# GpSimd's subtractions in pieces of 256 elements in a fp32 two-block model on one core

**Profile.** The page is one execution under the profiler, slowest core; times in us unless marked ns, Lnnn a source line. Parts: engine busy times, 40 slices in busy tenths (PEclk is TensorE's granted clock), DMA queues, the critical chain, the costliest instruction groups (busy, mean ns, idle before and its releaser), DMA issues.

```text
span 3298.1 us, 55446 instructions
## 1 busy us (share of the span) xinstructions
PE 3214.3 (97%) x21512; PEld 2911.7 (88%) x21512; DVE 1735.9 (53%) x2634; ACT 1120.2 (34%) x1590; POOL 1451.0 (44%) x661
## 2 busy tenths in 40 slices
PE   8999999999999999999999999999999999999999
PEld 7999988899999999999999887788888776788888
DVE  7363553477563546543662477533235678654434
ACT  4232433322332334332343222332324434243322
POOL 3564542122445654555542122444455442245555
PEclk9999999999999999999999999999999999999999
DMA  4333322133323333333332123333333433233333
GB/s 129 90 95 96 91 71 52 39 95 118 99 84 96 96 90 96 90 89 96 92 83 58 46 86 114 95 96 108 92 92 91 109 94 119 64 90 90 102 90 102
DMA packets 544860, 298.89 MB, mean 91 GB/s; under 512 B 23280, under 2 KB 528624, under 8 KB 544560
## 3 DMA queue, kind: packets, MB, share of 16 engines
q1 hardware_dynamic: 514128, 258.77, 27.7%
q10 hardware_dynamic: 30560, 37.72, 3.6%
HBM read 278.36 MB, written 16.91 MB: 90 GB/s over the span
## 4 chain that ended last, share of the span: by engine, by line
PE 62%; issue 25%; POOL 8%; DVE 4%; ACT 1%; DMA 1%; ACTq 1%; POOLq 0%; DVEq 0%; SPq 0%
PE pair L663 28%; PE pair L661 22%; PE aux L721 10%; POOL wl L526 6%; POOL SL L542 2%; DMA raw<-w_ffn_gate 0%; DVE tmp L1754 0%; ACTq L1513 0%; PE aux L690 0%; PE pair L1058 0%; PE aux L1117 0%; PE aux L1118 0%; DVE negt L2244 0%; DVE R L1702 0%; DVE R L1697 0%
## 5 line engine op out<-in xcount | busy, mean ns | idle before, releaser
L526 POOL TENSOR_TENSOR wl<-raw,wh 128x1024 fp32r<-128x1024 f32 (+4 forms) x513 | 1157.6, 2260 | 1808.0 <-ACT wh L1161 1606.6
L1161 ACT ACTIVATE wh<-raw 128x1024 fp32r<-128x1024 f32 (+4 forms) x513 | 490.2, 958 | 475.4 <-DMA raw<-ffn_w_down 153.7
L663 PE MATMUL pair<-xh,wh 128*128 128x264 f32 x2208 | 344.3, 290 | 18.7 <-DVE xl L1647 14.6
L1657 DVE SCALAR_TENSOR_TENSOR hT<-pair,hT 128x528 f32 (+3 forms) x144 | 100.8, 700 | 452.9 <-PE pair L663 259.0
L663 PE MATMUL pair<-xl,wh 128*128 128x264 f32 x2208 | 333.5, 285 | 0.0
L663 PE MATMUL pair<-xh,wl 128*128 128x264 f32 x2208 | 328.3, 285 | 0.0
L663 PEld LDWEIGHTS pair<-xh,wh 128*128 128x128 f32 x2208 | 295.5, 190 | 24.4 <-ACT wh L1161 9.4
L663 PEld LDWEIGHTS pair<-xl,wh 128*128 128x128 f32 x2208 | 295.3, 189 | 0.0
L663 PEld LDWEIGHTS pair<-xh,wl 128*128 128x128 f32 x2208 | 292.8, 189 | 0.0
L661 PE MATMUL pair<-xh,wh 128*128 128x512 f32 x920 | 255.1, 402 | 0.0
L661 PE MATMUL pair<-xl,wh 128*128 128x512 f32 x920 | 248.2, 395 | 0.0
(11 more groups left out here) (396 smaller groups left out, 5364.1 us busy)
## 6 DMA issues: line engine op xcount, KB each, us to landing
raw<-ffn_w_gu SPq DMA_DIRECT2D x176, 512.0 KB, 3.8
raw<-w_in SPq DMA_DIRECT2D x103, 512.0 KB, 3.9
raw<-ffn_w_down SPq DMA_DIRECT2D x64, 512.0 KB, 4.1
raw<-ffn_w_down SPq DMA_DIRECT2D x32, 384.0 KB, 3.5
raw<-w_out SPq DMA_DIRECT2D x24, 512.0 KB, 4.1
raw<-w_ffn_gate SPq DMA_DIRECT2D x22, 512.0 KB, 3.9
raw<-w_ffn_up SPq DMA_DIRECT2D x22, 512.0 KB, 3.8
gate_scratch<-gst ACTq DMA_DIRECT2D x32, 256.0 KB, 2.6
```

What stands on the lines that cost most here:

```text
L526: nc.gpsimd.tensor_tensor(wl[:, k % SPL, 0:n], raw[:, k % SPL, 0:n], wh[:, k % SPL, 0:n].bitcast(F32), ALU.subtract).then_inc(S["split_don ...
L663: mm = nc.tensor.matmul(pp[:, h, 0:th], wk, x[:, kk, t0 + h * th:t0 + (h + 1) * th], start=first, stop=last)
L1161: nc.scalar.activation(wh[:, k % SPL, 0:n], raw[:, k % SPL, 0:n], ACT.Copy).then_inc(S["split_hi"], 1)
L1657: v.scalar_tensor_tensor(halves(hm, T // 2), psum_pair(k, T // 2), factor, halves(hm, T // 2), ALU.mult, ALU.add).then_inc(S["evacuated"], 1)
```

**Starting point.**

- median of 3 runs: 3298.9 us
- the profiled execution: 3299.9 us, its span 3298.1 us
- PE busy: 3214.3 us (97%)
- DVE busy: 1735.9 us (53%)
- ACT busy: 1120.2 us (34%)
- POOL busy: 1451.0 us (44%), 661 instructions
- granted clock of TensorE: 0.991 of full
- L526 POOL (wl): 1157.6 us, 513 times
- L542 POOL (SL): 177.2 us, 72 times
- PE L721 waits for POOL SL L542: 10.6 us, 14 times, longest 1.1
- PE L721 waits for POOL wl L526: 3.5 us, 4 times
- DVE al L1757: 110 times: shortest 0.691, median 0.793, longest 2.474 us

**Computes.**

```
def swiglu(x, w_gu, w_down):
    gate, up = jnp.split(x @ w_gu, 2, axis=-1)
    return (jax.nn.silu(gate) * up) @ w_down
...
    for l in range(DEPTH):
        h = h + 0.5 * swiglu(rms_norm(h, ffn1_norm[l]), ffn1_w_gu[l], ffn1_w_down[l])
        ...
        h = h + 0.5 * swiglu(rms_norm(h, ffn2_norm[l]), ffn2_w_gu[l], ffn2_w_down[l])
...
        x = x + (jax.nn.silu(h2 @ w_ffn_gate[l]) * (h2 @ w_ffn_up[l])) @ w_ffn_down[l]
```

**Patch.** Each of POOL's subtractions with an even number of k-tiles is made as several instructions of two k-tiles (256 elements): four in place of one for 1,024 elements, three for 768, two for 512. The two instructions for `SL` become four each, and the second half of the gate unit two. The semaphore is still raised once, by the last piece. Every unit goes through `split`, in the feed-forwards and outside them. Units of two or three k-tiles stay one instruction.

```diff
             def split(l, k, kt, i=0):
-                n = kt * P
+
+                kp = 2 if kt % 2 == 0 else kt
                 pool.wait_ge(S["split_hi"], U(l, k, i) + 1)
-                nc.gpsimd.tensor_tensor(wl[:, k % SPL, 0:n], raw[:, k % SPL, 0:n], wh[:, k % SPL, 0:n].bitcast(F32),
-                                        ALU.subtract).then_inc(S["split_done"], 1)
+                for k0 in range(0, kt, kp):
+                    n = slice(k0 * P, (k0 + kp) * P)
+                    ins = nc.gpsimd.tensor_tensor(wl[:, k % SPL, n], raw[:, k % SPL, n], wh[:, k % SPL, n].bitcast(F32), ALU.subtract)
+                ins.then_inc(S["split_done"], 1)
...
                 split(l, k, KD, i)
                 for x in range(2):
                     pool.wait_ge(S["w_hi"], n * 2 + x + 1)
-                    sl = slice(1024 * x, 1024 * x + 1024)
-                    nc.gpsimd.tensor_tensor(SL[:, sl], ws32[:, sl], SH[:, sl].bitcast(F32), ALU.subtract).then_inc(S["w_lo"], 1)
+                    for y in range(4):
+                        sl = slice(1024 * x + 256 * y, 1024 * x + 256 * y + 256)
+                        ins = nc.gpsimd.tensor_tensor(SL[:, sl], ws32[:, sl], SH[:, sl].bitcast(F32), ALU.subtract)
+                    ins.then_inc(S["w_lo"], 1)
                 pool.wait_ge(S["split_hi"], U(l, k + 1, i) + 1)
-                nc.gpsimd.tensor_tensor(wl[:, s, HK4:2 * HK4], raw[:, s, HK4:2 * HK4], wh[:, s, HK4:2 * HK4].bitcast(F32),
-                                        ALU.subtract).then_inc(S["split_done"], 1)
+                for x in range(2):
+                    h = slice(HK4 + 256 * x, HK4 + 256 * x + 256)
+                    ins = nc.gpsimd.tensor_tensor(wl[:, s, h], raw[:, s, h], wh[:, s, h].bitcast(F32), ALU.subtract)
+                ins.then_inc(S["split_done"], 1)
```

**Estimate beforehand.** The prediction took TensorE, busy 97% of the span, to bound the kernel. Its terms, 17 + 11 + 5 - 10, were put at about 22 us more, giving 3321 us, range 3302 to 3338.

**Outcome.** Run time went up by 1.2%.

The changed kernel takes 3340.55 us (median of four runs, 3339.49 to 3340.74) against 3298.78 us before: a ratio of the fast runs of 1.0119, 95% interval 1.0102 to 1.0135 (the two medians alone give 1.0127). It is 1.2% slower. The forecast was 3321 us, and its range ended at 3338.

A forecast was written before the change was run, and what follows sets the result against it.

The forecast's parts named there:

- the slack: Seven-product blocks: SL is ready before TensorE wants it, by 1.36 us with 264-column matmuls and 0.82 us with 256-column ones.
- That TensorE sets the time and that the loss sits where it waits for SL: Whole kernel: TensorE, busy 97% of the span, bounds it; POOL costs only where TensorE stands right behind it, in seven-product blocks.
- A forecast wait of 0.6 us in a block: Blocks with 264-column matmuls: 1.5 + 0.5 - 1.36 gives about 0.6 us of wait, 27 times: 17 us.
- a forecast wait of 1.2 us: Blocks with 256-column matmuls: slack of 0.82 us leaves a wait of about 1.2 us, 9 times: 11 us.
- the 5 us forecast for their growth: The 14 waits that exist (10.6 us) grow by their full share, some 5 us more.
- How much later SL comes: Seven-product blocks: three sets of pieces add 1.5 us before SL's second half; DVE getting in earlier adds 0.5 us or so.
- DVE's shorter hold-ups elsewhere: Mostly attention and recurrence stages: DVE held up at most 0.7 us, not 2.4; 10 us of TensorE's waits taken back.
- The strongest case that the prediction made against itself: Each block: DVE starts the sums of weights a microsecond earlier, attention stages are freed, SL is not later: 3288 us.

**Why the prediction was wrong in size and right in direction.**

The main cause, measured: POOL makes SL, the low half of the summed weights, just ahead of TensorE in each of 36 seven-product blocks, and in pieces it comes later than TensorE wants it, by 1.53 us in a steady block (one that is not the first turn of its loop). With only SL put back whole and every other subtraction in pieces the kernel took 3294.7 us (0.24% less than before); with only SL in pieces it took 3346.6 us (1.31% more). The whole change took 3340.6 us, 1.19% more. The step that failed is the slack, the time by which SL was ready before TensorE wanted it: it was put at 1.36 us in 27 blocks and 0.82 in nine, and is 0.56 us in 18 of the 36 and nothing in ten.

One steady block of 264 columns in five kernels, us from the start of its first product (start of the sums of weights, start of POOL's low half of the up unit, start and end of SL, then TensorE's wait and the time from the block before; worked out from the timelines, the last period for two turns). In the last kernel everything is in pieces, and DVE waits until SL is made before it multiplies:

```
                    sums    low half  SL     SL ends  wait  period
before              -6.55   -3.78    -1.43   3.32     0     21.80
the change          -7.52   -3.79    -1.00   5.52     1.53  23.62
SL whole            -7.45   -3.78    -0.99   4.23     0.24  22.33
SL alone in pieces  -6.55   -3.78    -1.40   5.13     1.13  23.20
change, DVE held    -7.51   -3.78    -0.99   4.63     0.63  22.68 to 23.26
```

Added up over the blocks of each feed-forward (first start of SL to last end of SL, four stretches) and over the three stretches between them:

```
                    in the blocks     between them
before              1086.3            2085.8
the change          1144.7 (+58.4)    2068.1 (-17.7)
SL whole            1098.0 (+11.7)    2073.5 (-12.3)
SL alone in pieces  1135.8 (+49.5)    2083.2 (-2.6)
change, DVE held    1119.1 (+32.8)    2070.5 (-15.3)
```

Point by point:

- That TensorE sets the time and that the loss sits where it waits for SL: right. Its waits for SL grew from 10.6 to 58.3 us, and its busy time stayed within 2 us.
- The slack, the step that failed. The prediction took 1.36 us for all 27 blocks with 264-column matmuls from a single one, and it was the first turn of a loop, whose sums of weights had waited 3.19 us for a transfer of weights. Of these 27 blocks 18 have 0.56 us, six have 1.2 to 1.4, and three, the first of each feed-forward, have none. For the nine with 256 columns it took 0.82 us, again from the first turn of a loop; seven of them have none: six already waited 0.32 us, and the first of the feed-forward waited twice, 1.1 us each time. A forecast wait of 0.6 us in a block became 1.5 us in the steady ones and 0.9 to 1.0 in those like the one that had been looked at; a forecast wait of 1.2 us became 1.75 in six blocks. With the prediction's own delay of 2.0 us (1.5 of fixed cost and 0.5 of DVE) and the slack that each block really has, the 32 blocks other than the four first ones come to 45 us of new waits (an estimate), and 44.4 were measured; the prediction had 28.
- The waits that there were before, 14 of 10.6 us in all, lie in ten blocks that the 27 and the nine hold already, so that the 5 us forecast for their growth were counted on top. In the four first blocks of a feed-forward the waits grew by 3.2 us.
- How much later SL comes: nearly right in sum, wrong in parts. The prediction had 1.5 us of fixed cost and 0.5 us of DVE, which gets in between the pieces. Measured: 0.43 us for the low half in four pieces, 0.87 for SL in eight (5.62 against 4.75 with DVE held away), 0.90 for DVE, together 2.20 us. DVE was counted once and gets in twice: its multiply ends sooner, ScalarE's copy follows sooner, and so its subtraction falls inside SL as well. Holding DVE back took the changed kernel from 3340.6 to 3312.8 us; the same hold in the kernel before changed nothing in the time (3300.2 against 3300.5).
- What a wait costs: more than its idle time. The steady block lost 1.82 us for a recorded wait of 1.53, and 1.41 for 1.13 with SL alone in pieces. Nearly all of it can be read in the rows: groups of four matmuls start 0.48 us apart and are recorded 0.64 long, so a wait also loses the 0.16 by which two groups overlap, and the group behind the wait takes 0.75 us where it took 0.64. No term of the sum held this; over some 32 new waits 0.29 us each is 9 us. In one block of the changed kernel the granted clock fell to half for 6.8 us, some 2 us more by the distances of the groups.
- DVE's shorter hold-ups elsewhere: forecast 10 us, measured 17.7 us between the stretches with blocks. TensorE's waits for DVE in these stretches, added up, fell from 42.8 to 33.8 us (57.9 to 49.0 in the whole span). Another part may be its clock: the granted clock was half of full for 58.0 us of the three stretches before and for 44.4 after, and at half clock groups of four matmuls start 0.88 us apart where they start 0.48 apart at full, so these 13.6 us are worth 6 us at most (an estimate); the remaining 3 us stay open. Whether the shorter waits kept the clock up is not shown: it rests on one profiled execution of each kernel, with 54.6 us at half clock where SL was whole and 58.0 where SL alone was in pieces. The missing gain is why SL alone in pieces is as slow as the whole change or slower: it has the loss and not the gain.
- The strongest case that the prediction made against itself was that DVE would start the sums of weights a microsecond earlier and so free SL. The sums did start 0.97 us earlier (-6.55 to -7.52), and then took 3.73 us instead of 2.77, since POOL's pieces of the unit before ran between them; POOL's low half starts at -3.78 in both kernels. What DVE wins by getting in, it pays back to the pieces that follow.

So the sum of blocks was put at 17 (27 blocks) + 11 (nine blocks) + 5 (waits that there were) = 33 us and measured 58.4 (47.7 of waits, 9 of what a wait costs besides, 2 of clock), and the gain was put at 10 and measured 17.7; some 22 us were forecast (the terms give 23) where the span grew by 40.6. That the gain came out larger hid 8 us of the miss in the blocks.

The blocking itself goes as the Trainium skill says (SBUF — State Buffer, section "Who interferes with whom"): a VectorE instruction with two SBUF inputs contends with a GpSimd instruction that reads SBUF, over a port pair that is an exclusive lock, and one with a single SBUF input does not contend outside VectorE's 2-port modes. The traces agree: DVE's multiply of two SBUF tiles takes 0.71 us alone, 2.78 us behind a whole POOL instruction of 2.4 us, and at most 1.34 us in the changed kernel with its pieces of 0.74 us. It need not get in behind the first piece: with DVE held until SL was made it took up to 1.83 us, behind two. The add of a PSUM tile took 0.42 us at 227.74 in the changed kernel, in the middle of POOL's SL.

**What to carry to other kernels.**

Cutting an engine's instruction into pieces so that a neighbour gets in was a trade here: each time that DVE got in, POOL's row came later by some 0.45 us (0.90 us for two), and each piece more cost 0.14 us. Leave whole what the bottleneck waits for next, and cut only where the cut engine has microseconds to spare; here the same edit without its four lines for SL gains 0.24% in place of losing 1.2%. Take the slack from the turn that repeats most, not from the first of a loop.

**What was not expected of the hardware.**

- The fixed cost of a short POOL instruction is small: four pieces of 256 elements, from start to next start, take 2.79 us and one of 1,024 takes 2.35 to 2.37, so 0.14 us for each piece more. The slope, (2.36 - 0.70) / 768, is 2.16 ns an element. The Trainium skill (GPSIMD Engine Reference, section "3.1 Elementwise — side-by-side cycle accounting") gives about 2.6 cycles an element for an operation of two inputs and 1.2 GHz for the engine, 2.17 ns by our estimate; the trace agrees.
- Adding a wait to one engine sped the kernel up by 28 us, since it kept DVE's operations out of the row of work that TensorE was about to wait for: no piece of SL then took more than 0.768 us, where 1.251 us was the longest without the wait.
- The same waits did not always bring the same clock. With SL alone in pieces the first block of the first feed-forward had waits of 0.59, 1.96 and 0.54 us, and the granted clock fell to half for 6.8 us after the second of them; the first block of the third feed-forward had 0.67, 1.97 and 1.04 us and kept the full clock. What decides between them these traces do not show.
